# Backward decay exponentials in two PSUM banks, with the additions and one D·x step moved

### Which function is being tuned?

```python
# per direction, chunks of 128 positions, 8 groups of 4 heads
a_cs = jnp.cumsum(A, axis=-1)
L = jnp.where(tril, jnp.exp(jnp.minimum(a_cs[..., :, None] - a_cs[..., None, :], 0.0)), 0.0)
y_diag = jnp.einsum('bclgn,bcsgn,bgrcls,bcsgrp->bclgrp', C, B, L, X)
...                                  # states of the chunks, carried over: y_off
y = direction(0, False) + direction(1, True) + xs * d_skip     # both directions, and D times x
y = rmsnorm(y * silu(z), norm_w) @ w_out
```

### What does the change do?

The exponentials of the backward rows are written to bank 6 (heads 0 and 2) or bank 7 (heads 1 and 3) in place of the SBUF row they come from; the forward ones stay in SBUF. Each addition so reads one SBUF and one PSUM operand. The exponentials of heads 0 and 1 wait until the outputs of the group before have left these banks, those of heads 2 and 3 until the addition two heads before is done. The additions of heads 0 and 1 move to slot 0, ahead of the SiLU of the first z unit, that of head 2 to slot 1 ahead of the second z unit, and that of head 3 follows it; all four multiplications come after that (in the first group all four additions stand there). In all groups but the last, the D·x step (`within`) of the first half moves from the combination to a place between the convolution of slot 3 and the SiLU that waits for ScalarE's tanh. In the last group the matmuls of the states also wait for the additions, as they use banks 6 and 7.

```diff
--- before.py
+++ after.py
@@ -226,8 +226,8 @@
             sem("tr_done"), sem("x_nat_in"), sem("rows_in"), sem("mask_done"), sem("exp_done"), sem("m_done"))
         xdec_done, st_done, prev0_in, prev_done, diag_done, off_done = (
             sem("xdec_done"), sem("st_done"), sem("prev0_in"), sem("prev_done"), sem("diag_done"), sem("off_done"))
-        erows_sb, erows_out, edec_in, off_used, g_done, sq_in, sq_done = (
-            sem("erows_sb"), sem("erows_out"), sem("edec_in"), sem("off_used"), sem("g_done"), sem("sq_in"),
+        sum_done, erows_sb, erows_out, edec_in, off_used, g_done, sq_in, sq_done = (
+            sem("sum_done"), sem("erows_sb"), sem("erows_out"), sem("edec_in"), sem("off_used"), sem("g_done"), sem("sq_in"),
             sem("sq_done"))
 
         gs_hi, gs_done, ssq_mm, ssq_sb, rstdy, xres_in, h_half = (
@@ -718,10 +718,15 @@
             def exps(g, r):
 
                 act.wait_ge(mask_done, g * HPG + r + 1)
+                if r < 2:
+                    after(act, g_done, g * 2)
+                else:
+                    act.wait_ge(sum_done, g * HPG + r - 1)
                 for d in range(2):
                     for c in range(NC):
                         part = rows[:, d * HPG + r, c * P:(c + 1) * P]
-                        ins = nc.scalar.activation(part, part, ACT.Exp, bias=da[:, c, d, ds(g * HPG + r, 1)])
+                        dst = bank[6 + r % 2][:, c * P:(c + 1) * P] if d else part
+                        ins = nc.scalar.activation(dst, part, ACT.Exp, bias=da[:, c, d, ds(g * HPG + r, 1)])
                 ins.then_inc(exp_done, 1)
 
             def next_hi(k):
@@ -1008,14 +1013,18 @@
 
                 return t[:, c, :, ds(g * HPG, HPG)]
 
-            def pair_weights(g, heads):
+            def pair_sums(g, heads):
 
                 for r in heads:
                     dve.wait_ge(exp_done, g * HPG + r + 1)
-                    ins = V.tensor_tensor(rows[:, r, :], rows[:, r, :], rows[:, HPG + r, :], ALU.add)
-                own(ins)
+                    V.tensor_tensor(rows[:, r, :], rows[:, r, :], bank[6 + r % 2][:, :], ALU.add)\
+                        .then_inc(sum_done, 1)
+
+            def pair_weights(g):
+
                 dve.wait_ge(tr_done, g * 4 + 4)
-                for r in heads:
+                for r in range(HPG):
+                    dve.wait_ge(sum_done, g * HPG + r + 1)
                     V.tensor_tensor(rows[:, r, :], rows[:, r, :], bank[5][:, :], ALU.mult).then_inc(m_done, 1)
 
             def scan_ops(g, slot, half):
@@ -1052,7 +1061,8 @@
                     for j in range(2):
                         from_states(g, 2 * j, tmp)
                         from_states(g, 2 * j + 1, c_tan)
-                        within(g, j, half)
+                        if j == 1:
+                            within(g, j, half)
                         add_states(g, 2 * j, tmp)
                         add_states(g, 2 * j + 1, c_tan)
                         gated(g, j)
@@ -1098,15 +1108,20 @@
                     if slot >= 2 and last_g:
                         gated_lo(2 * slot - 2)
                         gated_lo(2 * slot - 1)
+                    first = isinstance(m, int) and m * 2 + half == 0
+                    if scan and slot < 2 and not first:
+                        pair_sums(m * 2 + half, ((0, 1), (2,))[slot])
                     if slot in slots and slot < 2:
                         silu(m, half, slot)
                     if scan and slot == 1:
-                        pair_weights(m * 2 + half, (0, 1))
-                        pair_weights(m * 2 + half, (2, 3))
+                        pair_sums(m * 2 + half, range(HPG) if first else (3,))
+                        pair_weights(m * 2 + half)
                     if slot in slots and slot >= 2:
                         conv(m, half, slot)
                     if scan and slot == 2:
                         scan_ops(m * 2 + half, slot, half)
+                    if scan and slot == 3 and slot in slots:
+                        within(m * 2 + half, 0, half)
                     if slot in slots and slot >= 2:
                         silu(m, half, slot)
                     if scan and slot > 2:
@@ -1131,7 +1146,7 @@
             ssd_iteration(-1, 1, range(4, 6), scan=False)
             ssd_iteration(0, 0)
             ssd_iteration(0, 1)
-            OWN_V = 2 * (4 * (TAPS - 2) + 2 + 3 + 6)
+            OWN_V = 2 * (4 * (TAPS - 2) + 3 + 6)
             with dve.Fori(1, 3) as m:
                 own.enter(m - 1, OWN_V)
                 ssd_iteration(m, 0)
@@ -1397,6 +1412,8 @@
                     pe.wait_ge(xdec_done, g * 2 + 2)
                     pe.wait_ge(x_nat_in, g * 3 + 3)
                     after(pe, g_done, g * 2)
+                    if last_g:
+                        pe.wait_ge(sum_done, g * HPG + HPG)
                     for k in range(3):
                         b = bank[state_banks(g)[k]]
                         for d, (c, i) in enumerate(((k, k), (3 - k, 2 - k))):
```

### Where does the old version spend its time?

One profiled execution on the slowest core, in us unless ns is written; L12 is line 12 of the kernel. 1 busy time (PEld: TensorE's weight loads), 2 busy tenths in 40 slices (PEclk: granted clock), 3 DMA queues, 4 the chain that ended last, 5 costly groups with the idle time before them and its releaser, 6 DMA issues.

```text
span 838.7 us, 11579 instructions
## 1 busy us (share of the span) xinstructions
PE 772.3 (92%) x3856; PEld 621.9 (74%) x3856; DVE 517.8 (62%) x880; ACT 402.5 (48%) x806; POOL 456.1 (54%) x258
## 2 busy tenths in 40 slices
PE   4998899988989898997899999899999999998797
PEld 3777787877877687885787888667777777776576
DVE  4757767684758747593772012367768667676732
ACT  7446463727364462826632144354554555545420
POOL 6457665838475664848465435654636545546211
PEclk9999999998999899999899999999999999999999
DMA  8364554642625554441352333323222223130002
GB/s 246 86 204 101 175 127 151 146 156 58 178 94 123 175 125 150 126 175 51 101 203 75 107 99 96 101 76 98 72 62 88 68 81 97 50 97 26 0 1 100
DMA packets 100196, 91.10 MB, mean 109 GB/s; under 512 B 5456, under 2 KB 87728, under 8 KB 97080
## 3 DMA queue, kind: packets, MB, share of 16 engines
q1 hardware_dynamic: 95760, 66.99, 27.0%
q10 hardware_dynamic: 4264, 23.50, 9.3%
q0 software_dynamic: 128, 0.05, 0.0%
HBM read 88.13 MB, written 2.39 MB: 108 GB/s over the span
## 4 chain that ended last, share of the span: by engine, by line
PE 37%; DVE 26%; issue 15%; ACT 10%; POOL 9%; DVEq 1%; DMA 1%; ACTq 1%; SPq 0%; POOLq 0%
PE bank L1328 33%; DVE c_acc L990 8%; POOL w_lo L486 5%; DVE rows L1015 3%; ACT rows L724 2%; POOL stat L477 2%; ACT ex L830 2%; DVE bank L1079 2%; DVE sbias L1195 2%; ACT w_hi L621 1%; DVE bank L1071 1%; ACT qkvz L895 1%; DVE ex L1206 1%; POOL rows L522 1%; ACT bank L672 1%
## 5 line engine op out<-in xcount | busy, mean ns | idle before, releaser
L486 POOL TENSOR_TENSOR w_lo<-w_raw,w_hi 128x1024 fp32r<-128x1024 f32 x104 | 258.6, 2489 | 244.0 <-ACT w_hi L621 243.9
L1328 PE MATMUL bank<-hn_hi,w_hi 128*128 128x512 f32 (+1 forms) x392 | 161.2, 411 | 22.1 <-DVE BT L1005 19.1
L1328 PE MATMUL bank<-hn_hi,w_lo 128*128 128x512 f32 (+1 forms) x392 | 156.2, 399 | 0.0
L1328 PE MATMUL bank<-hn_lo,w_hi 128*128 128x512 f32 (+1 forms) x392 | 156.0, 398 | 0.0
L621 ACT CAST w_hi<-w_raw 128x1024 fp32r<-128x1024 f32 x104 | 108.7, 1048 | 72.8 <-PE bank L1328 68.4
L1328 PE MATMUL bank<-w_hi,hn_hi 128*128 128x512 f32 x320 | 131.5, 411 | 7.7 <-DVE zT L1005 5.0
L1328 PE MATMUL bank<-w_hi,hn_lo 128*128 128x512 f32 x320 | 126.1, 394 | 0.0
L1328 PE MATMUL bank<-w_lo,hn_hi 128*128 128x512 f32 x320 | 126.1, 394 | 0.0
L990 DVE SCALAR_TENSOR_TENSOR c_acc<-bank,par,c_acc 128x510 f32<-128x510 f32 (+1 forms) x128 | 95.7, 748 | 24.2 <-ACT c_acc L665 15.4
L1328 PEld LDWEIGHTS bank<-hn_hi,w_hi 128*128 128x128 f32 (+1 forms) x392 | 75.3, 192 | 41.2 <-issue 21.7
L830 ACT ACTIVATE ex<-sbias,stat 128x512 f32<-128x512 f32 x64 | 45.7, 716 | 120.5 <-DVE stat L1199 120.5
(11 more groups left out here) (190 smaller groups left out, 1198.8 us busy)
## 6 DMA issues: line engine op xcount, KB each, us to landing
w_raw<-in_ssd_w_in SPq DMA_DIRECT2D x48, 512.0 KB, 4.0
w_raw<-in_attn_w_in SPq DMA_DIRECT2D x64, 256.0 KB, 3.1
rows<-acs_rows ACTq DMA_DIRECT2D x14, 1024.0 KB, 5.9
edec<-exp_rows ACTq DMA_DIRECT2D x16, 512.0 KB, 6.2
w_raw<-in_ssd_w_out SPq DMA_DIRECT2D x16, 512.0 KB, 3.6
w_raw<-in_attn_w_out SPq DMA_DIRECT2D x16, 256.0 KB, 3.1
wbias<-bias_rows SPq DMA_DIRECT2D x8, 448.0 KB, 4.4
rows<-in_x SPq DMA_DIRECT2D x4, 512.0 KB, 5.3
```

What stands on the lines that cost most here:

```text
L486: nc.gpsimd.tensor_tensor(w_lo[:, s, :], w_raw[:, s, :], f32(w_hi[:, s, :]), ALU.subtract)\
L1328: ins = T.matmul(dst, a[i], b[j], start=first and n == 0, stop=last and n == 2)
```

### How long did it take before?

| | before |
|---|---|
| time, median of 3 runs | 842.55 us (842.29 to 842.59) |
| the profiled execution | 840.41 us, span 838.7 us |
| TensorE matmul busy | 772.3 us (92%) |
| VectorE busy | 517.8 us (62%) |
| ScalarE busy | 402.5 us (48%) |
| GpSimd busy | 456.1 us (54%) |
| stretch with the scan | about 60 to 440 us of the span |

### What happened to the run time?

Run time went down by 2.5%.

The changed kernel takes **821.72 us** (median, 821.54 to 822.04) against 842.57 us: 20.85 us less, a ratio of **0.9753 (95% interval 0.9739 to 0.9767)**. The profiled execution took 821.67 us with a span of 819.9 us, 18.8 us less span than before.

What follows compares the result with a forecast made beforehand. TensorE was taken to do nearly everything, standing still mainly for VectorE's B row (17.6 us). Of these waits 10 us and of the lower clock 7 us should go, together 17 us, less 2 us for new waits: 827.5 us, range 817 to 838.

Steps and rivals of the forecast that it cites:

- GpSimd holds up additions of two SBUF rows: VectorE's decay-row additions: GpSimd beside them delays VectorE when both operands lie in SBUF; two took 4.52 us in one group.
- 18 us of saved addition time: VectorE's chain: with a PSUM operand, 32 additions should lose 32 x 0.56 = 18 us.
- the move as its companion: Three of four additions move ahead of the chain to the B row, into VectorE's waits.
- The D·x move, 0.7 us per group: Once per group, the D·x step of about 0.75 us fills a VectorE wait of 0.67 us.
- some 3 us in groups with slow additions and 0.7 us in the others: VectorE's chain gains 3 us in about half of the groups, until the evacuation holds it; 0.7 us in the others.
- 10 us were taken: TensorE's seven waits for VectorE's B row, 17.6 us in all: 10 us expected to go.
- Of the clock, 7 us were to come back: Projection matmuls after long waits: a lower clock costs 2.8 us in three or four places; some 7 us should go.
- 2 us for new waits: Taken off the gain, as ScalarE's last exponentials now stand directly before the last addition: 2 us.
- a handshake between ScalarE and VectorE over the two banks: PSUM banks tie exponentials to additions and outputs: 1 us lost per group, TensorE's waits stay, about 850 us; slower 0.06.

### Why was the prediction right, and where it was not?

The forecast was 827.5 us within 817 to 838 us; the kernel took 821.72 us, so the direction and the range held, and the gain was 20.85 us where 15 us were forecast.

**The main cause.** Before, VectorE's four additions of decay rows, each of two SBUF tiles, stood on the serial chain from the second z unit to the B row (the finished B unit, which frees the bank that TensorE projects into next), and in about every second group GpSimd's weight subtractions ran beside them: two additions took 4.52 us there, 1.29 us where GpSimd was idle. The chain fell behind: in the two such groups of the four in the middle TensorE waited 1.6 and 2.0 us for the state carry, then 3.5 us for the B row, and its next 24 matmuls took 8.3 to 8.4 us in place of 5.7 us, at the lower of the clock's two levels (1.2 in place of 2.4 GHz) for about the first half of them, which began 0.43 us apart and the later ones 0.23 us; the mean granted clock was 0.93 from 254 to 302 us, and 1.00 after the change. The change takes three additions off that chain and puts one D·x step into a wait for the tanh. With these two moves alone, and the additions still of two SBUF rows and still slow (1307 ns), the kernel took 0.9795 of the time before (0.9745 to 0.9846), TensorE's waits over the four middle groups were 6.6 us as with the full change, and a group took 44.3 us in both, against 47.8 us before. So these two moves are enough in the middle groups; whether the PSUM operand with the D·x step would do the same without the places was not run.

**That GpSimd holds up additions of two SBUF rows: right.** The slow ones lie beside GpSimd instructions: the one that began 0.08 us behind a weight subtraction ended only 0.5 us after it, and additions with GpSimd idle took 0.64 us each. Not every one beside GpSimd was slow; of two that met, the one that began first could take its usual time and the other grew, as when a VectorE multiplication of two SBUF tiles took 0.69 us and the weight subtraction begun 0.11 us later took 2.80 us in place of 2.4 us. With a PSUM operand an addition takes 0.69 us even while GpSimd works (at 196.03 us, beside its `x_dec` from 194.68 us on). The page "SBUF — State Buffer" of the Trainium skill (section "SBUF: two separate sides") says that a VectorE instruction with two SBUF inputs and a GpSimd instruction that reads SBUF need the same pair of ports, and that the one that starts first holds it for its whole length; the two additions of 4.52 us and the subtraction of 2.80 us agree.

**18 us of saved addition time as the lead, the move as its companion: the saving came, but it is not what the gain rests on.** Addition time fell from 38.8 to 21.9 us, yet with the additions back on SBUF rows the middle groups took no longer. The operand alone, in the six middle groups, gave 0.9893 (0.9841 to 0.9946), the places alone 0.9883 (0.9825 to 0.9941): either clears the same hold-up, and they don't add. With both but without the D·x move the kernel took 0.9866 (0.9829 to 0.9903). Where the additions were not moved, in the first group, the operand does show: TensorE waited 1.4 us for GpSimd's `x_dec` and not 2.8 us. The operand alone has a catch that was not seen: the multiplications of the state carry also read two SBUF tiles, and with the chain earlier one of them met GpSimd in one of the four middle groups (2.88 us in place of 0.68 us), so a wait of 3.4 us came back.

**The D·x move, 0.7 us per group: right in size.** It took 0.65 us of waiting from each middle group (9.2 us without it, 6.6 us with it, over four). In time it gave more: 0.9937 (0.9911 to 0.9963) alone, and with the additions moved 0.9753 in place of 0.9866. One cause is in the traces: some waits for the B row of 2.1 to 2.9 us are followed by slow matmuls, and none of 1.9 us or less is. Which ones are, no row tells, so how much of this a single execution gets is luck.

**The sum, term by term.** The chain was to gain some 3 us in groups with slow additions and 0.7 us in the others. In the middle groups both hold: a slow group lost its wait for the carry (1.6 and 2.0 us) and, by the additions' move, 1.2 us of its wait for the B row (3.5 to 2.3 us), the others nothing by it (2.2 to 2.3 us before, and the same with the additions moved and the D·x step not), and the D·x move took its 0.65 us from each. With three or four slow groups of seven these terms add up to 12 to 14 us, of which 10 us were taken, without a reason given, and all as waits for the B row. Of those 7.4 us went (17.6 to 10.2 us). Of the clock, 7 us were to come back; an estimate from span times missing clock gives 838.7 x 0.024 - 819.9 x 0.015 = 7.8 us. The term that was mis-sized is the last, 2 us for new waits: none came on the chain, since in the middle groups the exponentials that VectorE now waits for are ready early enough that the next convolution still waits 0.6 us for the evacuation. Instead, waits that the sum left out went too: TensorE's 3.6 us for the state carry and 1.4 us of its wait for GpSimd's `x_dec`; one wait for z grew by 1.1 us. 7.4 + 7.8 + 3.6 + 1.4 - 1.1 = 19.1 us, beside 18.8 us of span. The misses cancel in part, 2.6 us too many at the B row against 2 us taken off and 5.0 us left out, so that the forecast came as near as it did is partly luck.

**The way to a slower time, a handshake between ScalarE and VectorE over the two banks: it did not show.** ScalarE's exponentials take no longer in PSUM (358 ns) than in SBUF (395 ns). From 60 to 430 us ScalarE was idle for 3.0 us before those into SBUF, all of it for GpSimd's masked rows and as long as in the kernel before, and for 0.0 us before those into the banks.

### What carries over to other kernels?

Before making a slow instruction faster, see whether it can stand in a wait of its engine: here additions that stayed nearly twice as slow cost the middle groups nothing once they were off the chain (44.3 us a group with either operand). Where an engine pair collides, speeding up one instruction can move the collision to the next of its kind, as it did here in one group of four, so look at what comes after it. A wait of TensorE is worth more than its length where its clock falls behind it; price both from the rows.

### What did the runs show of the hardware that was not expected?

Waits of TensorE of nearly the same length were followed by matmuls at different rates: in one trace 24 matmuls took 5.7 us behind a wait of 2.34 us and 7.31 us behind one of 2.32 us. Behind the waits of up to 1.9 us for the B row in the full change, they took 5.7 to 5.8 us each time; behind the four of 3.4 to 3.5 us (the kernel before and the two with the operand alone), 7.3 to 8.4 us each time.

One kernel's times fell into two clusters: on the two chips of the trials the kernel before took 833.71 to 834.51 us in four of 25 executions, at a granted clock of 0.982 to 0.984, and 837.13 to 843.49 us in the others, at 0.974 to 0.976.

A collision with GpSimd can lengthen both sides: beside the slow additions of the kernel before, `sq_acc` additions took 1.73 and 1.75 us in two groups, against 1.27 to 1.30 us in the groups between, where GpSimd met no addition, and 1.28 to 1.31 us in the changed kernel, where the additions read PSUM.
